# Where the causal mask of one query tile is applied: GpSimd's product on the exponentials, or identity matmuls on the scores

**Profile.** How to read it: one execution, slowest core, us unless ns; L and a number is a source line. 1 busy time by engine, 2 the same in 40 slices (tenths; PEclk the granted TensorE clock), 3 DMA queues, 4 the chain that set the end, 5 groups by cost and what they waited for, 6 DMA issues and landing times.

```text
span 3152.6 us, 51093 instructions; the slowest of 8 cores (3146.8 to 3152.6 us)
## 1 busy us (share of the span) xinstructions
PE 2972.3 (94%) x17856; PEld 1532.2 (49%) x17856; DVE 1969.8 (62%) x2537; ACT 1623.6 (51%) x2021; POOL 1123.1 (36%) x1093
## 2 busy tenths in 40 slices
PE   3999999999999999999999999999999999999997
PEld 0444444556566644444444444446566565444443
DVE  6786785485553367469757958736664526663971
ACT  3462342356786944356346414514568597453542
POOL 7364241232242124146526524313223221330631
PEclk9999999999999999999999999999999999999998
DMA  6454354453414045455537534545342501552634
GB/s 146 61 82 70 58 92 74 83 95 55 71 33 74 2 81 92 73 114 115 88 66 156 88 55 80 89 73 95 68 81 42 86 3 32 90 88 53 132 64 99
DMA packets 72742, 244.13 MB, mean 77 GB/s; under 512 B 8080, under 2 KB 8720, under 8 KB 72496
## 3 DMA queue, kind: packets, MB, share of 16 engines
q0 software_dynamic: 53776, 206.95, 39.7%
q1 hardware_dynamic: 17568, 31.81, 3.6%
q10 hardware_dynamic: 1152, 2.10, 0.2%
HBM read 430.85 MB, written 16.78 MB: 142 GB/s over the span
## 4 chain that ended last, share of the span: by engine, by line
PE 76%; DVE 11%; issue 5%; ACT 5%; POOL 2%; DMA 1%; DVEq 0%; SPq 0%; ACTq 0%; POOLq 0%
PE PS L550 32%; PE PS L595 18%; PE PS L818 6%; DVE arena L1167 6%; PE PS L663 3%; ACT arena L1090 3%; PE PS L792 3%; PE PS L521 3%; PE PS L784 2%; PE PS L738 2%; PE PS L701 2%; PE PS L451 1%; PE PS L749 1%; DVE H L1167 1%; DVE xTs L1167 1%
## 5 line engine op out<-in xcount | busy, mean ns | idle before, releaser
L550 PE MATMUL PS<-H,ring 128*128 128x512 bf16 x5632 | 1227.5, 380 | 26.8 <-DVE arena L1167 24.4
L1167 DVE SCALAR_TENSOR_TENSOR arena<-PS,vecs,arena 128x1023 f32<-128x1023 f32 x704 | 890.9, 1278 | 201.1 <-ACT uh L977 122.0
L550 PEld LDWEIGHTS PS<-H,ring 128*128 128x128 bf16 x5632 | 549.4, 98 | 696.4 <-issue 42.4
L974 ACT ACTIVATE arena<-PS,vecs 128x1024 f32<-128x1024 f32 x352 | 423.0, 1202 | 522.1 <-PE PS L550 520.9
L1090 ACT ACTIVATE arena<-PS,kq 128x1024 bf16<-128x1024 f32 (+3 forms) x544 | 581.9, 1112 | 122.1 <-PE PS L792 86.8
L595 PE MATMUL PS<-arena 128*128 128x512 bf16 x2816 | 623.7, 380 | 8.2 <-DMA arena<-wdn 4.1
L1695 POOL TENSOR_TENSOR arena<-arena 128x1024 bf16<-128x1024 f32 x176 | 416.2, 2365 | 590.4 <-ACT arena L960 589.9
L595 PEld LDWEIGHTS PS<-arena 128*128 128x128 bf16 x2816 | 275.7, 98 | 342.9 <-issue 13.7
L818 PE MATMUL PS<-arena 128*128 128x129 bf16 x4352 | 335.1, 220 | 28.9 <-DVE arena L1481 20.1
L818 PEld LDWEIGHTS PS<-arena 128*128 128x128 bf16 x4352 | 284.7, 98 | 134.0 <-issue 51.9
L1358 DVE TENSOR_TENSOR xTs<-xTs,PS 128x512 f32<-128x512 f32 x128 | 87.3, 686 | 348.9 <-PE PS L595 348.9
(11 more groups left out here) (131 smaller groups left out, 2659.8 us busy)
## 6 DMA issues: line engine op xcount, KB each, us to landing
ring<-wup POOLq DMA_DIRECT2D x176, 512.0 KB, 6.2
arena<-wdn POOLq DMA_DIRECT2D x64, 704.0 KB, 7.6
xTs<-xT SPq DMA_DIRECT2D x64, 256.0 KB, 8.9
ring<-wk POOLq DMA_DIRECT2D x32, 512.0 KB, 6.1
ring<-wq POOLq DMA_DIRECT2D x32, 512.0 KB, 6.2
ring<-wv POOLq DMA_DIRECT2D x32, 512.0 KB, 6.2
ring<-wo POOLq DMA_DIRECT2D x32, 512.0 KB, 6.2
outT<-xTs SPq DMA_DIRECT2D x56, 256.0 KB, 4.7
```

The costliest lines, as they stand in the source:

```text
L550: m = pe.matmul(bank(2 * p + half), lhsT=w[:, kc, 128 * part:128 * part + 128], rhs=H[half][:, kc, :], start=kc == 0, stop=kc == 7)
L974: act.activation(out=y, in_=PS[:, 1024 * p:1024 * p + 1024], func=AF.Identity, bias=vcol(C_CB + l * 44 + ch), scale=vcol(C_CW + (l * 3 + 2 ...
L1167: return dve.scalar_tensor_tensor(out=out, in0=in0, scalar=scalar, in1=in1, op0=op0, op1=op1)
```

**Timings so far.**

- measured times, us: 3153.13, 3381.5, 3384.29
- the profiled execution's time, us: 3154.16
- its span on the slowest core (core 3), us: 3152.6
- TensorE (PE) busy: 2972.3 us, 94%
- VectorE (DVE) busy: 1969.8 us, 62%
- ScalarE (ACT) busy: 1623.6 us, 51%
- GpSimd (POOL) busy: 1123.1 us, 36%
- granted TensorE clock, mean of core 3: 0.993
- the chain that ended last: PE 76%, DVE 11%, issue 5%, ACT 5%, POOL 2%

**Reference program.**

```python
def block(args):                       # one block of queries
    qi, i = args
    s = jnp.einsum('bqchd,bkchd->bchqk', qi, k).astype(jnp.float32) * sm_scale
    qpos = i * Q_BLOCK + jnp.arange(Q_BLOCK)
    mask = kpos[None, :] <= qpos[:, None]
    s = jnp.where(mask, s, jnp.finfo(jnp.float32).min)
    p = jax.nn.softmax(s, axis=-1)
    attn = p[:, 0] - lam_full * p[:, 1]          # c = 0 and c = 1
    return jnp.einsum('bhqk,bkhe->bqhe', attn.astype(v.dtype), v)
```

**Modification.**

`mask_after(t)` says in which tile the mask comes after the exponential. It now says so for none. In tile 2 the scores of the two diagonal units get two 128x128 identity matmuls each (64 units with diagonal tiles on a core, thus 128 matmuls), the values wait for the exponential alone, and GpSimd's 64 products are gone. The load of the triangle stays.

```diff
 def mask_after(t):
 
-    return t == 2
+    return False
```

**Effect.** Change in run time: +0.17%.

| | before | after |
|---|---|---|
| median of 23 runs each, us | 3153.97 | 3158.1 |
| lowest run, us | 3150.88 | 3156.26 |
| ratio after/before, 95% interval | | 1.0017 (1.001 to 1.0024) |
| TensorE busy, us (matmuls) | 2972.3 (17856) | 2979.5 (17984) |
| GpSimd busy, us | 1123.1 | 1080.8 |

The ratio leaves out the executions of either kernel in which the cores of a die had a lower granted clock; two of the three times shown with the kernel before, 3381.5 and 3384.29 us, are such ones. The changed kernel is slower by 0.0017 x 3154 = 5.4 us (3.2 to 7.6), small but clear of zero.

A forecast was written before the change was run, and what follows sets the result against it. The prediction took TensorE, 94% busy, to bound the kernel where the change acts. Identity matmuls add 7.0 us and removed waits save 1.1 us: 6 us over the profiled 3154.16 us, about 3160 us, range 3151 to 3172 us (8 in 10).

The forecast's parts named there:

- The sum: Whole kernel: 7.0 us added less 1.1 us saved, 6 us more than the profiled 3154.16 us, about 3160 us.
- What an identity matmul costs: Tile 2's diagonal units: a pair occupies TensorE for 0.11 us, weight loads hidden; 64 pairs add 7.0 us.
- The saving: GpSimd's 64 products removed: TensorE's values waited for them only 4 times, so about 1.1 us is gained.
- the rest of GpSimd's 43 us: GpSimd's products, some 43 us: nearly all off the path; the freed time starts nothing else that TensorE waits for.
- TensorE bounds the kernel where the change acts: Tile 2: TensorE, 94% busy over the whole span, feeds ScalarE, idle 0.90 us before a diagonal unit's exponential.
- The other sentence of that step: ScalarE in tile 2: its back-to-back exponentials move along with TensorE's 0.11 us delay per diagonal unit and add nothing.
- The strongest way to a slower end: Score units' semaphore: later by 0.28 us, plus a matching wait two units later, 64 times: 36 us, giving 3190 us.

**Why the prediction was right in its sum, and where its account was too simple.**

**The main cause.** Moving the mask of tile 2 from GpSimd to TensorE made the kernel slower by 5.4 us (ratio 1.0017, 1.001 to 1.0024), because 128 identity matmuls of 0.055 us were put where TensorE itself sets the pace. A pass (one query of one head, six units of scores) has two halves: in the first TensorE runs without a pause up to the scores of the second diagonal unit and their mask, and ScalarE waits for them; in the second ScalarE makes its exponentials back to back, and TensorE pauses for them. The identity matmuls stand in the first, and a pass grew from 7.17 to 7.39 us. With both masks made, the kernel took 3160.89 us, 6.9 us over the kernel before (ratio 1.0022); removing the GpSimd products gave back only 1.6 us of that by the length of the tile, so the changed kernel ends between.

**The sum.** Forecast were 7.0 us added and 1.1 us saved, 6 us in all, and about 3160 us. Measured were 6.9 us for the addition alone and 5.4 us for the whole (3.2 to 7.6), with a median of 3158.1 us against 3153.97. The base of the sum was the profiled execution, 3154.16 us, and the median of 23 runs bears it out. The median of the three times then known was 3381.5 us; against that figure 3160 us would read as a gain of 6.5%, where the sum is a loss of 6 us.

**What an identity matmul costs.** 0.055 us was read from a pair in tile 1. The changed kernel has 0.11 us for a pair in tile 2, and with four copies of each identity matmul eight took 0.45 us, 0.056 each, while the kernel grew by 27 us over the kernel before. The Trainium skill, "TensorE: Matmul & The Clock Gate", section "Back-to-back issue gap", states about 56 ns for an isolated 128-column gap, but about 81 ns sustained where each matmul has a weight load. By the latter, an estimate from that page, the addition would be 128 x 0.081 = 10.4 us. Here every identity matmul has its own weight load, and the trace agrees with the first figure (0.055 to 0.056 us) and not with the second.

**The saving.** 1.1 us was read from the waits of TensorE for the product. It lay where the trace of before had it, at the end of the tile, where two waits of 0.27 and 0.28 us stood before the last values. But this term was too small: with no mask at all in tile 2's diagonal blocks the passes stayed at 7.17 us and the tile took 113.6 us in place of 114.5, 1.6 us for both sequences; the time of that kernel (ratio 0.9997, 0.9988 to 1.0007) can't resolve so little. A listed wait counts from the modelled end of the matmul before it; TensorE's weight loads stood idle for 0.42 and 0.43 us at these two places. That the rest of GpSimd's 43 us lay off the path was right.

**The step that failed: "TensorE bounds the kernel where the change acts".** This rested on its 94% busy time and on ScalarE standing idle for 0.90 us before a diagonal exponential, with ScalarE as the engine that TensorE feeds. It is true of half a pass only; in the other half TensorE waits for ScalarE. With 128 idle identity matmuls behind the values of the two diagonal units the kernel took 3154.92 us, a ratio of 1.0003 (0.9993 to 1.0012): of the 7.0 us that TensorE's price would give about 1 remained, since there ScalarE works back to back and TensorE has pauses of its own, which took them in. The same matmuls behind the values of the first two units of a pass gave 3160.33 us, ratio 1.0019 (1.0008 to 1.0029), and a tile 2 longer by 7.0 us over both sequences, the full price. So a price per matmul holds by place. The forecast sum came out because the mask's matmuls have to stand in the first half, which the idleness of 0.90 us does show and the busy time of 94% doesn't; that the wider reason did no harm was luck. The other sentence of that step, that ScalarE's stretch moves along with TensorE's and adds nothing, was right: the wait of TensorE at the next scores stayed at 0.23 us, also with four copies.

**The strongest way to a slower end** that was named was a further delay of 0.56 us per diagonal unit through the semaphore and ScalarE, 36 us and 3190 us. It didn't come: TensorE's waits for ScalarE at the scores were 26.3 us in all before and 26.4 after.

**What to carry to other kernels.**

An engine that is 94% busy can still have places where more work is free. Find the wait that recurs once per pass, see which engine runs without a pause from there to the next hand-over, and price an added instruction at its full occupancy only in that engine's half; in the other half, compare it with the pauses. Taking 43 us of work off an engine that others wait for only 1.1 us in total was worth 1.6 us here, and a move onto the engine that feeds the loop has to be paid from it.

**What the runs showed of the hardware.**

128-column matmuls with a weight load each followed one another at 0.055 to 0.056 us in this stream. Against the kernel with no mask in tile 2, one copy of the 128 identity matmuls cost 7.0 us and four copies 28.4 us, four times as much, so no start-up cost of a group shows. 128 idle matmuls into unread columns of a PSUM bank in use by an accumulation, put into TensorE's half, cost 7.0 us as well, 0.055 us each: nothing beyond their occupancy. The same work put into TensorE's pauses, 0.22 us per pass, left the pass at 7.17 us; only at the end of the tile, in passes without projections, did 0.1 us of it per pass show.
